# The four products with the 0/1 head matrix as two fp32r passes each, in a hybrid decoder layer

## The edit

Each of the four products with `bd` becomes two fp32r passes, over a high part `sh` (a ScalarE copy rounded to fp32r) and a low part `sl` (VectorE, the value less `sh`), with an fp32r copy `bdr` of the matrix. One pair of buffers `sh`, `sl` serves all four, so each split waits for the product before it. New table entries place the splits: `ksplit` in slot 11 (the product stays in 13), `bsplit` in slot 1 (the bonus goes from 2 to 4), `yfin` in slot 41 (the mean stays in 43), `vsplit` in 43 (the variance goes from 44 to 46). `pairwise` goes from slot 5 to 6.

```diff
 EARLY = {
     8: ["lowrank"],
     10: ["kp", "ksq"],
+    11: ["ksplit"],
     13: ["kk_sum"],
...
 LATE = {
     0: ["turn", "ar", "rg_gates"],
-    2: ["gate", "bonus"],
-    4: ["rg_decay"],
-    5: ["pairwise"],
-    6: ["rg_root"],
+    1: ["bsplit"],
+    2: ["gate"],
+    4: ["rg_decay", "bonus"],
+    6: ["pairwise", "rg_root"],
...
+    41: ["yfin"],
     42: ["fin"],
-    43: ["mean"],
-    44: ["var"],
+    43: ["mean", "vsplit"],
+    46: ["var"],
...
+            sh, sl, bdr = mb("sh", [P, NT], F32R), mb("sl", [P, NT], F32R), mb("bdr", [P, P], F32R)
...
+            def head_sums(out, name, one):
+
+                pe.wait_ge(lo_part, part_count(name, one))
+                mm(out, bdr[:], sh[:], True, False)
+                return mm(out, bdr[:], sl[:], False, True)
...
                 elif name == "kk_sum":
                     pe.wait_ge(sig_ready, 2 * it + 2)
-                    pe.wait_ge(ksq_ready, one)
-                    mm(bank[7][:, 0:NT], bd, ksq[:], True, True).then_inc(kk_mm, 1)
+                    head_sums(bank[7][:, 0:NT], "ksplit", it).then_inc(kk_mm, 1)
...
                 elif name == "bonus":
-                    pe.wait_ge(bt_ready, one)
-                    mm(bank[5][:, 0:NT], bd, bv[:], True, True).then_inc(bonus_mm, 1)
+                    head_sums(bank[5][:, 0:NT], "bsplit", one).then_inc(bonus_mm, 1)
...
                 elif name == "mean":
-                    pe.wait_ge(yf_ready, one)
-                    mm(bank[4][:, 0:NT], bd, yf[:], True, True).then_inc(mean_mm, 1)
+                    head_sums(bank[4][:, 0:NT], "yfin", one).then_inc(mean_mm, 1)
                 elif name == "var":
-                    pe.wait_ge(ysq_ready, one)
-                    mm(bank[5][:, 0:NT], bd, ysq[:], True, True).then_inc(var_mm, 1)
+                    head_sums(bank[5][:, 0:NT], "vsplit", one).then_inc(var_mm, 1)
...
-                    act.activation(ksq[:], zk[:], ACT.Square, scale=ptu[:, KK:KK + 1]).then_inc(ksq_ready, 1)
+                    act.activation(ksq[:], zk[:], ACT.Square, scale=ptu[:, KK:KK + 1]).then_inc(squared, 1)
+                    if not (isinstance(it, int) and it == 0):
+                        act.wait_ge(bonus_mm, it)
+                    act.wait_ge(squared, 1 if isinstance(it, int) and it == 0 else 2 * it)
+                    act.activation(sh[:], ksq[:], ACT.Copy).then_inc(hi_part, 1)
...
+                elif name == "bsplit":
+                    if not (isinstance(p, int) and p == 0):
+                        act.wait_ge(var_mm, p)
+                    act.wait_ge(bt_ready, one)
+                    act.activation(sh[:], bv[:], ACT.Copy).then_inc(hi_part, 1)
...
+            def low_part(name, one, whole):
+                dve.wait_ge(hi_part, part_count(name, one))
+                tt_(sl[:], whole[:], sh[:].bitcast(F32), ALU.subtract).then_inc(lo_part, 1)
+
             def early(name, it, rg):
                 one = it + 1
-                if name == "kp":
+                if name == "ksplit":
+                    if not (isinstance(it, int) and it == 0):
+                        dve.wait_ge(bonus_mm, it)
+                    low_part("ksplit", it, ksq)
+                elif name == "kp":
...
+                elif name == "bsplit":
+                    if later:
+                        dve.wait_ge(var_mm, p)
+                    low_part("bsplit", one, bv)
+                elif name == "yfin":
+                    dve.wait_ge(kk_mm, one if isinstance(one, int) and one == KT else one + 1)
+                    low_part("yfin", one, yf)
+                elif name == "vsplit":
+                    low_part("vsplit", one, ysq)
```

More of the change, by code:

```diff
@@ L283, in program @@
         cst_in, cst2_in, rows_in, xs_in, xp_in, xp2_in = sems("cst_in cst2_in rows_in xs_in xp_in xp2_in")
-        xt_mm, par_mm, xt_act, xt_dve, xt_moved = sems("xt_mm par_mm xt_act xt_dve xt_moved")
+        xt_mm, xt_act, xt_dve, xt_moved = sems("xt_mm xt_act xt_dve xt_moved")
         sq_ready, sq_done, acc_ready, sum_mm = sems("sq_ready sq_done acc_ready sum_mm")
@@ L294, in program @@
         gb_saved = sems("gb_saved0 gb_saved1")
-        early_in, low_mm, sig_ready, decay_ready, ksq_ready = sems("early_in low_mm sig_ready decay_ready ksq_ready")
+        early_in, low_mm, sig_ready, decay_ready, squared = sems("early_in low_mm sig_ready decay_ready squared")
         kk_mm, ss_ready, kk_root, early_end = sems("kk_mm ss_ready kk_root early_end")
@@ L314, in program @@
         fin_mm, fin_read, fin_saved = sems("fin_mm fin_read fin_saved")
-        yf_ready, mean_mm, yc_ready, ysq_ready, var_mm, var_ready, y_root, rwo_ready = sems(
-            "yf_ready mean_mm yc_ready ysq_ready var_mm var_ready y_root rwo_ready")
-        dve_rg, dve_ch = sems("dve_rg dve_ch")
+        yf_ready, mean_mm, yc_ready, var_mm, var_ready, y_root, rwo_ready = sems(
+            "yf_ready mean_mm yc_ready var_mm var_ready y_root rwo_ready")
+        dve_rg, dve_ch, hi_part, lo_part = sems("dve_rg dve_ch hi_part lo_part")
         split_hi, split_lo, gated, merged, merged_hi, merged_lo = sems("split_hi split_lo gated merged merged_hi merged_lo")
@@ L358, in squares, with part_count @@
             return (nsq + nrm)[j % 4]
+        def part_count(name, one):
+            if isinstance(one, int) and one == 0:
+                return 1
+            end = isinstance(one, int) and one == KT
+            return 4 * one + {"bsplit": -2, "ksplit": -1, "yfin": -1 if end else 0, "vsplit": 0 if end else 1}[name]
         def head_rows(h):
@@ L697, in _ @@
                     done = pe.transpose(bank[b][:, k * NPAR:(k + 1) * NPAR], rows[0:NPAR, cols], cst[0:NPAR, C_ID:C_ID + NPAR])
-                done.then_inc(par_mm, 1)
+                done.then_inc(xt_mm, 1)
             def norm(k):
@@ L1129, in _ @@
             for b in range(2):
-                act.wait_ge(par_mm, b + 1)
+                act.wait_ge(xt_mm, 11 + b)
                 act.activation(par[:, 8 * b:8 * b + 8, :], bank[b][:, 0:8 * NPAR].rearrange("p (k t) -> p k t", k=8), ACT.Copy).then_inc(xt_act, 1)
@@ L1225, in stage @@
                     act.activation(rs[rc, :], bank[4][rc, g * P:(g + 1) * P], ACT.Copy).then_inc(r_read[c], 1)
-                elif name == "fin":
+                elif name == "yfin":
                     act.wait_ge(y_mm, NCH * one)
                     act.activation(yf[:, SAMP:], bank[7][:, SAMP:NT], ACT.Copy).then_inc(yf_ready, 1)
+                    act.wait_ge(kk_mm, one if isinstance(one, int) and one == KT else one + 1)
+                    act.wait_ge(yf_ready, one)
+                    act.activation(sh[:], yf[:], ACT.Copy).then_inc(hi_part, 1)
+                elif name == "fin":
                     act.wait_ge(fin_mm, one)
@@ L1232, in stage @@
                     act.wait_ge(yc_ready, one)
-                    act.activation(ysq[:], yc[:], ACT.Square).then_inc(ysq_ready, 1)
+                    act.activation(ysq[:], yc[:], ACT.Square).then_inc(squared, 1)
+                    act.wait_ge(mean_mm, one)
+                    act.wait_ge(squared, 2 * KT if isinstance(one, int) and one == KT else 2 * one + 1)
+                    act.activation(sh[:], ysq[:], ACT.Copy).then_inc(hi_part, 1)
                 elif name == "var":
@@ L1297, in step @@
                             early(name, it)
+            act.activation(bdr[:], bd, ACT.Copy)
             step(0, "loop", False)
```

## The program it belongs to

```python
kk = hd(k * k_kk)
kk = kk * lax.rsqrt(jnp.maximum(jnp.sum(kk * kk, axis=-1, keepdims=True), 1e-24))
...
S_last, y = lax.scan(step, S0.astype(f32), (...))
mu = jnp.mean(y, axis=-1, keepdims=True)
var = jnp.mean(jnp.square(y - mu), axis=-1, keepdims=True)
y = ((y - mu) * lax.rsqrt(var + GN_EPS)).reshape(B, T, D_ATT) * gn_w + gn_b
bonus = jnp.sum(r_h * k_h * r_k, axis=-1, keepdims=True) * v_h
out = (y + bonus.reshape(B, T, D_ATT)) * g
```

## Where the time went without the edit

| | us |
|---|---|
| median of 3 runs | 2558.71 (2558.49 to 2561.07) |
| profiled execution: its own time / span | 2557.95 / 2556.2 |
| TensorE (PE) busy | 2496.2 (98%) |
| VectorE (DVE) busy | 1541.4 (60%) |
| ScalarE (ACT) busy | 1121.2 (44%) |
| chain that ended last: PE / DVE | 88% / 7% |
| granted PE clock | 0.993 of full |

### Its profile

How to read it: one execution, slowest core, us unless ns; L and a number is a source line. 1 busy time by engine, 2 the same in 40 slices (tenths; PEclk the granted TensorE clock), 3 DMA queues, 4 the chain that set the end, 5 groups by cost and what they waited for, 6 DMA issues and landing times.

```text
span 2556.2 us, 66537 instructions
## 1 busy us (share of the span) xinstructions
PE 2496.2 (98%) x27456; PEld 2351.7 (92%) x27456; DVE 1541.4 (60%) x2797; ACT 1121.2 (44%) x1521; POOL 62.6 (2%) x59
## 2 busy tenths in 40 slices
PE   5999999999999999999999999999999999999997
PEld 4988888888888888888999999999999999999997
DVE  5677777777677777775544566555445444445654
ACT  3445555555554554554433333444334324323333
POOL 0000000000000000000000000000000000000000
PEclk8999999999999999999999999999999999999999
DMA  5634344343434434343667665565655655665654
GB/s 162 157 100 115 101 109 117 100 116 101 113 103 117 114 104 115 99 115 106 179 183 223 187 174 164 165 164 164 168 161 165 172 162 161 172 164 159 169 151 119
DMA packets 700235, 363.65 MB, mean 142 GB/s; under 512 B 43969, under 2 KB 698723, under 8 KB 699363
## 3 DMA queue, kind: packets, MB, share of 16 engines
q1 hardware_dynamic: 700046, 360.70, 52.1%
HBM read 346.07 MB, written 14.59 MB: 141 GB/s over the span
## 4 chain that ended last, share of the span: by engine, by line
PE 88%; DVE 7%; issue 2%; DMA 1%; ACT 1%; SPq 0%; DVEq 0%; ACTq 0%
PE bank L633 87%; DVE wl L1790 2%; PE bank L662 1%; DVE xc L1451 1%; DVE th L1448 1%; DMA raw<-w_in 1%; DVE wl L1445 0%; DVE xc L1454 0%; DVE yc L1451 0%; ACT ysq L1233 0%; DVE nrm L1451 0%; DVE ysq L1448 0%; DMA nsq<-ga_scratch 0%; DVE ue L1576 0%; DVE kp L1454 0%
## 5 line engine op out<-in xcount | busy, mean ns | idle before, releaser
L633 PE MATMUL bank<-xh,wh 128*128 128x288 f32 (+1 forms) x3136 | 991.8, 316 | 17.0 <-DVE xl L1448 7.7
L633 PE MATMUL bank<-xh,wl 128*128 128x288 f32 (+1 forms) x3136 | 929.0, 296 | 1.6 <-issue 1.6
L633 PE MATMUL bank<-xl,wh 128*128 128x288 f32 (+1 forms) x3136 | 929.7, 296 | 0.0
L633 PEld LDWEIGHTS bank<-xh,wh 128*128 128x128 f32 x3136 | 590.9, 188 | 49.1 <-issue 14.0
L1445 DVE TENSOR_TENSOR wl<-raw,wh 128x2048 fp32r<-128x2048 f32 x206 | 472.0, 2291 | 238.3 <-ACT wh L1100 238.2
L633 PEld LDWEIGHTS bank<-xl,wh 128*128 128x128 f32 x3136 | 591.7, 189 | 5.4
L633 PEld LDWEIGHTS bank<-xh,wl 128*128 128x128 f32 x3136 | 591.4, 189 | 1.9 <-issue 1.9
L633 PE MATMUL bank<-sbh,wl 128*128 128x288 f32 x1792 | 534.0, 298 | 0.0
L633 PE MATMUL bank<-sbh,wh 128*128 128x288 f32 x1792 | 529.6, 296 | 2.0 <-DVE wl L1445 2.0
L633 PE MATMUL bank<-sbl,wh 128*128 128x288 f32 x1792 | 529.5, 295 | 0.0
L1100 ACT ACTIVATE wh<-raw 128x2048 fp32r<-128x2048 f32 x206 | 392.6, 1906 | 290.3 <-PE bank L633 276.6
(11 more groups left out here) (298 smaller groups left out, 2394.3 us busy)
## 6 DMA issues: line engine op xcount, KB each, us to landing
raw<-w_in SPq DMA_DIRECT2D x116, 1024.0 KB, 6.2
raw<-w_up SPq DMA_DIRECT2D x64, 1024.0 KB, 6.2
raw<-w_down SPq DMA_DIRECT2D x64, 1024.0 KB, 5.8
raw<-w_rg_o SPq DMA_DIRECT2D x16, 1024.0 KB, 6.0
raw<-w_rw_o SPq DMA_DIRECT2D x16, 1024.0 KB, 6.0
raw<-w_o SPq DMA_DIRECT2D x16, 1024.0 KB, 5.9
raw<-w_ple_gate SPq DMA_DIRECT2D x16, 1024.0 KB, 5.9
s<-state_rwkv SPq DMA_DIRECT2D x32, 128.0 KB, 4.3
```

What stands on the lines that cost most here:

```text
L633: return pe.matmul(out, lhsT, rhs, start=start, stop=stop, skip_group_check=True)
```

## Forecast, written ahead of the run

TensorE, busy 98% of the span, was taken to bound the mixer loop. 2558.7 - 18 (gain) + 39 (key norm's wait) + 12 (`pairwise` wait) + 2 (last weight half) gave about 2593; predicted 2592 us, range 2570 to 2606.

## On the chip

Change in run time: +2.7%.

The changed kernel takes 2627.6 us (median of 6 runs, 2621.2 to 2631.7) against 2558.6 us before: ratio 1.027, 95% interval 1.026 to 1.028, so 69 us more. The profiled executions span 2622.7 and 2556.2 us, 66.5 us apart.

What follows compares the result with a forecast made beforehand.

Steps and rivals of the forecast that it cites:

- the wait ahead of the small `pairwise` matmuls: Mixer loop, TensorE: bonus read on VectorE at 1168.5, `pairwise` ready at 1167.7; 0.8 us in 16 steps, about 12 us lost.
- The gain, 18 us: TensorE products with `bd`: 0.22 us saved in each of 64, 14 us; variance's wait for its square gone, 4 us.
- The wait for the key norm's low part: Key-norm product on TensorE waits some 2.6 us for VectorE, behind a weight half, in 15 steps: 39 us lost.
- A last weight half that holds up the next step: A step's last weight half on VectorE, behind the variance's split, may add 2 us.
- The strongest way to the faster side: VectorE reaches the key split before the product, bonus read in time: only the gain left, about 2541 us; faster 0.08.

## Afterwards

### Why the prediction had the side right and the size wrong

The main cause of the 69 us: TensorE, which before hardly waited in the mixer loop, now waits 4.8 us in nearly every step (2.42, 0.70 and 1.70 us, 70 us in all) for operations that stand late in VectorE's order. In many steps its clock also falls to half for 3.4 us or more around the end of the longest of these waits, about 14 us in all.

The forecast was 2592 us (2570 to 2606), about 33 us more; the measured 69 us are twice that. Three steps of its sum failed: the wait ahead of the small `pairwise` matmuls was put at 12 us and measured 24.6, and two costs had no term at all, the wait for the bonus's low part (9.5 us) and the clock (about 14 us).

- **The gain, 18 us: right.** The prediction took the f32 product at 0.49 us and two fp32r passes at 0.27, and counted 0.23 us of a wait for its square that the variance's product loses. Two passes hold TensorE 0.27 us after the change, and the wait for the square is gone. With only the mean's and the variance's products split, 5 us less and 6.2 us of new waits make 11 us, against 10.7 by these prices. The f32 product's 0.49 us are as long as 3.7 passes of 0.132 us. The Trainium skill, "FP8 and Floating Point Precision", section "TensorE Precision Notes", says that true FP32 is four passes through the array; the trace comes near that.
- **The wait for the key norm's low part, forecast as 2.6 us a step or 39 us: right.** It measured 2.42 us, 36 us in 15 steps. Putting only that operation ahead of two others and one weight half in VectorE's order cut the wait to 0.53 us and the time by 33 us (2594.8 us); the waits for low parts fell by 29 us, and 2 steps in place of 8 had a stretch at half clock. The Trainium skill, "TensorE: Matmul & The Clock Gate", section "Architectural detail: the array is 16× 32×32, not 1× 128×128", says that ScalarE and VectorE take their queues strictly first in, first out; the trace agrees: the low part's input was ready 5.1 us before VectorE came to it, and it ran right behind the weight half ahead of it.
- **The wait ahead of `pairwise`, forecast as 0.8 us: mis-sized.** It measured 1.70 us in each of 14 loop steps and 0.4 us in the first and the last, 24.6 us in all in place of 12. The prediction took the time at which TensorE is ready from the last step of the kernel before, which is straight code. There TensorE sits idle 1.63 us between the gate products of the RG-LRU and the output gate's product; in a step of the loop it doesn't. Counted from the start of the transposes, TensorE comes to `pairwise` after 7.5 us in the loop step and after 9.3 in the last one, while ScalarE's exponential, behind which the bonus is read, ends after 7.7 and 8.8 us: in the loop TensorE is there first, in the last step it isn't. In the kernel before, from the start of the transposes to the output gate's product are 3.48 us in a loop step (first view) and in the last step TensorE waits on the way (second view):

```profile
1088.79 0.60 PE L662 MATMUL bank<-cst,btk 128*128 128x128 f32 x4
...
1092.27 1.13 PE L633 MATMUL bank<-low,g2s 128*128 128x288 f32 x4
```

```profile
1162.16 0.40 PE L633 MATMUL bank<-xh,wl 128*128 128x288 f32 x1 [1.63 <-issue]
```

The last step of the changed kernel shows the same (timeline, PE): a wait of 0.36 us, where the loop steps have 1.70.

```profile
1232.47 0.25 PE L643 MATMUL bank<-ar,btk 64*32 64x32 f32 x5 [0.36 <-issue]
```

- **The wait for the bonus's low part: missed.** It is 0.70 us a step, 9.5 us in all. The prediction had seen VectorE begin a step 2 us later, because the variance comes two slots later, and had not carried that on to this product. With the variance's product alone back in f32 and in its old slot, this wait is gone.
- **The clock: missed.** No term of the sum allowed for it. The changed kernel loses 12 us to stretches at half clock in the 15 distances between VectorE's reads of the mean, one read a step (each distance times what its granted clock lacks to 1), and about 2 us more ahead of them. Steps with such a stretch are 8 of 15. In every kernel that keeps the wait of about 2.4 us they are many: 7 with the bonus product read ahead of two other VectorE operations, 14 with the variance's product back in f32, 14 with the bonus back. With the key norm's low part moved ahead, or its product back in f32, they are 2, and both begin 0.9 to 1.1 us behind the 1.70 us wait ahead of `pairwise`. With key norm and bonus both back, no wait above 0.51 us is left in the loop steps and there is no such stretch. The Trainium skill, "TensorE: Matmul & The Clock Gate", section "What's actually happening", says that the array's clock is gated by how busy it has been recently, between 1.2 and 2.4 GHz; the rows show those two levels. Why equal waits are followed by a fall in 8 steps of one kernel and in 14 of another was not isolated.
- **A last weight half that holds up the next step, forecast as 2 us: did not happen.** TensorE's waits for these halves sum to 2.4 us over the kernel after and 4.3 before.

The sum, with sizes as measured: waits 45.3 (low parts) + 24.6 (`pairwise`) - 14 (64 products) - 4 (the square) + 14 (clock) = 66 us, against 66.5 us between the two spans. So close a fit is in part luck, since the clock's 14 us are an estimate. The strongest way to the faster side in the prediction was that VectorE would reach the key split ahead of the product after all; it did not.

The splits as such are not the cause: with only the mean's and the variance's products split and the other two left in f32, the kernel took 2555.0 us against 2560.0, a ratio of 0.998 (0.997 to 0.999). With only the key norm's product back in f32 it took 2589.5 us, with only the bonus back 2599.9 us: 40 and 29 us less of the loss, and 74 with both. A kernel with all four splits and both operations moved ahead was not run.

### What to carry to other kernels

When an input of the bottleneck engine moves to an engine that works through a fixed order, its price is the place in that order and not its duration: 0.45 us of VectorE work cost 2.4 us of TensorE a step, and the same work three operations earlier 0.5 us. Read the slack from a step of the loop that repeats, not from a peeled last one, and carry a delay on to every later operation of the same engine. When a wait of some microseconds enters an otherwise dense stream of matmuls, allow for the clock behind it: here it added a fifth to the loss.

### What the runs showed of the hardware that was not expected

- A wait of 2.3 to 2.5 us in a loop in which TensorE is otherwise busy was often followed by 3.4 us at half clock (1.2 GHz), in three of the kernels now and then by 6.8 us. Where the fall came relative to the wait varied: in the changed kernel eight of nine began 0.8 to 1.7 us after TensorE was busy again and one 0.4 us before; with the bonus read first, three began 0.8 to 0.9 us before the wait was over. In each of the two kernels whose longest wait in a loop step was 1.7 us, 2 of the 14 such waits were followed by one.
- These dips of the clock can outweigh the change that is tested: with the variance's product put back, one wait of 0.70 us a step went away and the kernel was still some 7 us over the changed one, because 14 steps in place of 8 had a dip (mean granted clock 0.979 against 0.987). A comparison of two kernels by time alone would have read this as the cost of the f32 product.
